# Full 128-row and 128-column TensorE tiles in place of 64-row and 64-column ones, prompt scores three sets ahead in a ring of four PSUM banks, and all transposes of the samples in one bank

### What is the reference?

```
z = rms_norm(h, g_pre_mix) @ w_in                 # one projection, split into the inputs of both head groups
q = (rms_norm(c_q) @ w_uq).reshape(B, S, 8, 128 + 64)
q_nope, q_rope = q[..., :128], q[..., 128:]
q_rope = x * cos + rotate(x) * sin                # rotary, 64 wide
scores = q_lat . c_kv + q_rope . k_rope           # k_rope: one 64-wide key for all 8 heads
o = softmax(scores * scale, chunk-causal mask) @ c_kv
log_a = log_sigmoid(g_lr @ w_ga + b_ga) / 16      # gate of the gated linear attention: 16 inputs and a bias
attn[t, s] = q_t . decay . k_s   (s <= t);  o = attn @ v + (q e^b) @ S0
h += rms_norm(mix @ w_out);  h += rms_norm((silu(f @ w_gate) * (f @ w_up)) @ w_down);  h += sigmoid(h @ w_ple_gate) * (p @ w_ple)
```

### What does the change do?

Every stationary tile with fewer than 128 rows or columns that the prompt's work and most of the samples' work use is filled up to 128 by 128, the missing rows with zeros:

- L342: `onef` gets 128 rows, 127 of them zero. L575: `kgT[64:128]` is set to one (before: 64 to 95), `WGA` to zero around its 17 rows, and the contraction runs over all 128 rows. POOL waits for the memsets ahead of the load of `w_ga`.
- L622, L623: one 128x128 matmul per head (the part that was left out is computed and not read).
- L1093, L1096: the weight is laid out as 256 columns per head, so that one group of four matmuls gives the 64 rotary outputs in partitions 0 to 63 and the swapped ones in 64 to 127. DVE multiplies both at once with a 128-row table, and adds the halves.
- L1292, L1349, L1341: contraction over 128 rows. For this `q_ropeT[64:128]` (POOL), `krT_r[i][64:128]` (POOL, three), `kgT[64:128]` and `q_m[64:128]` (DVE) are set to zero. L1359 keeps its 64 rows.
- The ring has four banks (PS[0], PS[1], PS[2], PS[6]), scores run three sets ahead, and all transposes go to PS[5], so each waits for the copy of the one before it.

```
-            e.memset(onef, 1.0).then_inc(s_init, 1)
-            e.memset(kgT[64:96, :], 1.0).then_inc(s_init, 1)
+            e.memset(onef, 0.0).then_inc(s_init, 1)
+            e.memset(WGA, 0.0).then_inc(s_init, 1)
+            e.memset(kgT[64:128, :], 1.0).then_inc(s_init, 1)
+            e.wait_ge(s_init, 2)
+            e.memset(onef[0:1, :], 1.0).then_inc(s_init, 1)
...
-                e.matmul(PS[3][0:T, :], lhsT=kgT[64:81, s * 128:s * 128 + T], rhs=WGA[64:81, :], start=True, stop=True,
+                e.matmul(PS[3][0:T, :], lhsT=kgT[:, s * 128:s * 128 + T], rhs=WGA, start=True, stop=True,
...
-                    e.matmul(PS[5][:, c + 64:c + 128], lhsT=kT, rhs=qT[:, 64:128], start=h == 0, stop=True, skip_group_check=True)
-                    i = e.matmul(PS[5][0:64, c:c + 64], lhsT=kT[:, 0:64], rhs=qT[:, 0:64], start=False, stop=True,
+                    i = e.matmul(PS[5][:, h * 128:(h + 1) * 128], lhsT=kT, rhs=qT, start=h == 0, stop=True,
...
             e.wait_ge(s_p, p_at[("q", 16)] + 1)
             e.dma_start(out=WUQ, in_=w_uq_t.rearrange("p (k n) -> p k n", k=4)).then_inc(s_wuq, 16)
+            e.wait_ge(s_p, p_at[("r", 23)] + 1)
+            e.memset(q_ropeT[64:128], 0.0).then_inc(s_init, 1)
...
-                for c in range(4):
-                    e.matmul(px, lhsT=WUQ[:, c, h * 192 + 128:h * 192 + 192], rhs=c_qnT[:, c, t0:t0 + N], start=c == 0,
-                             stop=c == 3, skip_group_check=True)
-                for c in range(4):
-                    i = e.matmul(pxr, lhsT=WUQ[:, c, 1536 + h * 64:1600 + h * 64], rhs=c_qnT[:, c, t0:t0 + N], start=c == 0,
-                                 stop=c == 3, skip_group_check=True)
+                for c in range(4):
+                    i = e.matmul(PS[4 + n % 2 * 2][:, 0:N], lhsT=WUQ[:, c, h * 256 + 128:h * 256 + 256], rhs=c_qnT[:, c, t0:t0 + N],
+                                 start=c == 0, stop=c == 3, skip_group_check=True)
...
-                dve_step(e.tensor_tensor(out=ta[0:64, 0:N], in0=px, in1=ROPQ[0:64, 0, t0:t0 + N], op=ALU.mult))
-                k = dve_step(e.tensor_tensor(out=tb[0:64, 0:N], in0=pxr, in1=ROPQ[0:64, 1, t0:t0 + N], op=ALU.mult))
+                k = dve_step(e.tensor_tensor(out=ta[:, 0:N], in0=PS[4 + n % 2 * 2][:, 0:N], in1=ROPQ[:, t0:t0 + N], op=ALU.mult))
...
+                    for i in range(3):
+                        e.memset(krT_r[i][64:128, :], 0.0).then_inc(s_init, 1)
...
-                e.matmul(PS[v % 3][:, lo:512], lhsT=kgT[0:64, ks], rhs=q_ropeT[0:64, h, q_cols(a, s)], start=False,
+                e.matmul(SC[v % 4][:, lo:512], lhsT=kgT[:, ks], rhs=q_ropeT[:, h, q_cols(a, s)], start=False,
...
-                if u >= 2:
-                    trans_ready(e, u - 2)
+                if u >= 1:
+                    trans_ready(e, u - 1)
...
-                        e.matmul(PS[v % 3], lhsT=q_m[0:64, q, :], rhs=krT_r[c % 3][0:64, :], start=False, stop=True,
+                        e.matmul(SC[v % 4], lhsT=q_m[:, q, :], rhs=krT_r[c % 3], start=False, stop=True,
...
-                if t + 2 < NS:
-                    scores(t + 2)
+                if t + 3 < NS:
+                    scores(t + 3)
                 pv(t)
...
+            e.memset(q_m[64:128], 0.0).then_inc(s_qm, 1)
+            e.memset(kgT[64:128, :], 0.0).then_inc(s_qm, 1)
             e.wait_ge(s_qlat, 5)
             e.tensor_copy(out=ckvn[0:64, :], in_=PSB[2][0:64, 0:512]).then_inc(s_qm, 1)
```

More of the change, by code:

```diff
@@ L963, in build_program @@
         sgb_r = [hole(0, i * 2048, (512,), F32) for i in range(2)]
-        ta_r = [[A.at(t_at + x * 4096 + i * 2048, (512,), F32) for i in range(2)] for x in range(2)]
+        ta_r = [A.at(t_at + i * 2048, (512,), F32) for i in range(2)]
         rsq = lnv
@@ L1200, in build_program @@
         n_alpha = lambda g: g - g // 9
-        ring_use = [("ex", 0, k) for k in range(8)] + [("sc", 0), ("sc", 1)]
+        ring_use = [("ex", 0, k) for k in range(8)] + [("sc", 0), ("sc", 1), ("sc", 2)]
         tr_use = []
         for t, (a, s) in enumerate(SETS):
-            if t + 2 < NS:
-                ring_use.append(("sc", t + 2))
+            if t + 3 < NS:
+                ring_use.append(("sc", t + 3))
             if expand_after(a, s) is not None:
@@ L1229, in ring_free @@
         def ring_free(e, v):
[L1230 removed]
+            if v < 4:
                 return
[L1232 removed]
+            k = ring_use[v - 4]
             if k[0] == "sc":
@@ L1338, in sample_step @@
                         for c in range(4):
-                            e.matmul(PS[v % 3][:, 0:16], lhsT=q_s[:, c, q, :], rhs=ckvT[:, c, new], start=c == 0, stop=False,
+                            e.matmul(SC[v % 4][:, 0:16], lhsT=q_s[:, c, q, :], rhs=ckvT[:, c, new], start=c == 0, stop=False,
                                      skip_group_check=True)
-                        e.matmul(PS[v % 3][:, 0:16], lhsT=q_m[0:64, q, :], rhs=kgT[0:64, new], start=False, stop=True,
+                        e.matmul(SC[v % 4][:, 0:16], lhsT=q_m[:, q, :], rhs=kgT[:, new], start=False, stop=True,
                                  skip_group_check=True).then_inc(s_ssc, 1)
@@ L1392, in c_pe @@
             e.wait_ge(s_wuv, 32)
-            e.wait_ge(s_qm, 3)
+            e.wait_ge(s_qm, 5)
+            e.wait_ge(s_init, 8)
             for k in range(8):
                 expand(0, k)
-            scores(0)
-            scores(1)
+            for t in range(3):
+                scores(t)
             e.wait_ge(s_qs, 4)
+            e.wait_ge(s_init, 11)
             for t, (a, s) in enumerate(SETS):
-                if t + 2 < NS:
-                    scores(t + 2)
+                if t + 3 < NS:
+                    scores(t + 3)
                 pv(t)
@@ L1409, in trans_out @@
             k = tr_use[u]
-            bank = PSB[5 + u % 2]
+            bank = PSB[5]
             if k[0] == "OT":
@@ L1474, in c_act @@
                 k_copy(0, k)
-            exp_set(0)
-            exp_set(1)
+            for t in range(3):
+                exp_set(t)
             for t, (a, s) in enumerate(SETS):
-                if t + 2 < NS:
-                    exp_set(t + 2)
+                if t + 3 < NS:
+                    exp_set(t + 3)
                 if s == 8 * (a % 2) + 7:
@@ L1564, in c_dve @@
                 v_copy(0, k)
-            mask_set(0)
-            mask_set(1)
+            for t in range(3):
+                mask_set(t)
             for t, (a, s) in enumerate(SETS):
-                if t + 2 < NS:
-                    mask_set(t + 2)
+                if t + 3 < NS:
+                    mask_set(t + 3)
                 if a and s == 1:
```

53 lines of the change are left out of this document (25 added, 28 removed).

### What did one profiled run look like?

How to read it: one execution, slowest core, us unless ns; L and a number is a source line. 1 busy time by engine, 2 the same in 40 slices (tenths; PEclk the granted TensorE clock), 3 DMA queues, 4 the chain that set the end, 5 groups by cost and what they waited for, 6 DMA issues and landing times.

```text
span 2262.5 us, 35574 instructions; the slowest of 8 cores (2222.5 to 2262.5 us)
## 1 busy us (share of the span) xinstructions
PE 2120.9 (94%) x13510; PEld 1022.5 (45%) x13510; DVE 614.9 (27%) x1437; ACT 610.1 (27%) x1238; POOL 169.2 (7%) x317
## 2 busy tenths in 40 slices
PE   4979999989999999998999999999999999996799
PEld 2644444444443344344454444444444444443244
DVE  2843333345443343213611011011010000004533
ACT  2633454222354554433311011011011111113211
POOL 2000000100011122000010000000000000001000
PEclk9989999999899998999999999999999999998888
DMA  9950011633376686939563444333303343337811
GB/s 169 175 118 11 10 20 20 113 104 56 61 121 104 113 136 99 172 59 229 170 117 70 75 75 75 71 66 69 57 10 56 74 77 70 60 68 165 205 56 60
DMA packets 76932, 205.61 MB, mean 91 GB/s; under 512 B 12879, under 2 KB 21600, under 8 KB 75744
## 3 DMA queue, kind: packets, MB, share of 16 engines
q0 software_dynamic: 45488, 155.33, 40.4%
q1 hardware_dynamic: 31280, 48.01, 6.7%
HBM read 333.30 MB, written 25.31 MB: 159 GB/s over the span
## 4 chain that ended last, share of the span: by engine, by line
PE 85%; DMA 8%; DVE 3%; ACT 2%; issue 2%; POOL 0%; SPq 0%; DVEq 0%; ACTq 0%; POOLq 0%
PE ps L1767 28%; PE ps L1786 14%; PE ps L566 9%; PE ps L1813 4%; PE ps L1741 4%; DMA arena<-h_dram 3%; PE ps L1073 3%; PE ps L1292 2%; PE ps L1308 2%; DMA arena<-x_t 2%; PE ps L332 2%; PE ps L1290 1%; PE ps L1365 1%; PE ps L1309 1%; PE ps L1274 1%
## 5 line engine op out<-in xcount | busy, mean ns | idle before, releaser
L1767 PE MATMUL ps<-arena 128*128 128x512 bf16 (+1 forms) x4224 | 649.8, 317 | 1.2 <-DVE arena L1944 1.2
L1767 PEld LDWEIGHTS ps<-arena 128*128 128x128 bf16 x4224 | 316.3, 98 | 333.3 <-issue 1.6
L1786 PE MATMUL ps<-arena 128*128 128x512 bf16 (+1 forms) x2112 | 329.7, 317 | 0.0
L1786 PEld LDWEIGHTS ps<-arena 128*128 128x128 bf16 x2112 | 157.3, 98 | 164.2 <-issue 0.2
L566 PE MATMUL ps<-arena 128*128 128x512 bf16 (+1 forms) x960 | 221.4, 386 | 5.2 <-ACT arena L761 3.9
L1953 DVE TENSOR_TENSOR arena<-arena,ps 128x512 bf16<-128x512 f32 (+1 forms) x132 | 66.5, 530 | 548.6 <-ACT arena L1876 548.1
L1876 ACT ACTIVATE arena<-ps 128x512 f32<-128x512 f32 (+1 forms) x132 | 62.5, 474 | 566.0 <-PE ps L1767 565.9
L1813 PE MATMUL ps<-arena 128*128 128x512 bf16 (+1 forms) x768 | 148.0, 355 | 15.9 <-DVE arena L1981 15.9
L1916 DVE SCALAR_TENSOR_TENSOR arena<-arena 128x512 f32<-128x512 f32 (+1 forms) x64 | 48.7, 778 | 392.6 <-ACT arena L1824 392.6
L566 PEld LDWEIGHTS ps<-arena 128*128 128x128 bf16 (+1 forms) x960 | 92.7, 100 | 117.6 <-issue 18.6
L1846 ACT COPY arena<-ps 128x512 f32<-128x512 f32 (+1 forms) x96 | 44.4, 462 | 346.8 <-PE ps L1786 273.1
(11 more groups left out here) (237 smaller groups left out, 1940.9 us busy)
## 6 DMA issues: line engine op xcount, KB each, us to landing
arena<-w_gu_t POOLq DMA_DIRECT2D x88, 512.0 KB, 7.0
arena<-c_ft POOLq DMA_DIRECT2D x32, 512.0 KB, 5.8
arena<-c_tok POOLq DMA_DIRECT2D x32, 512.0 KB, 8.8
arena<-w_down_t POOLq DMA_DIRECT2D x32, 512.0 KB, 6.4
arena<-x_t POOLq DMA_DIRECT2D x16, 512.0 KB, 45.0
arena<-w_out_t POOLq DMA_DIRECT2D x16, 512.0 KB, 20.4
arena<-w_pg_t POOLq DMA_DIRECT2D x16, 512.0 KB, 44.1
y_outT<-arena SPq DMA_DIRECT2D x32, 256.0 KB, 2.0
```

The source lines that it names most:

```text
L1767: i = e.matmul(ps, lhsT=slot(place[t])[:, k, :], rhs=fT[:, k, COL[c]], start=k == 0 and (x == 0 or c != "R"), stop=k == 15, skip_group_che ...
L1786: i = e.matmul(PS[ix % 5][:, 0:WID[c]], lhsT=slot(place[t])[:, k % 16, :], rhs=act[:, k, :], start=k == 0, stop=k == 43, skip_group_check= ...
```

### How long did it take before?

| | |
|---|---|
| time, median of 3 runs | 2245.67 us (2242.57 to 2246.35) |
| time of the profiled execution | 2264.01 us |
| its span on the slowest core (core 4) | 2262.5 us |
| spans of the 8 cores | 2222.5 to 2262.5 us |
| PE busy | 94% of the span |
| DVE, ACT, POOL busy | 27%, 27%, 7% |

### Did it help?

The edit saved 3.1% of the run time.

The changed kernel takes **2174.4 us** (2174.24 and 2174.65; the first is the profiled execution) against 2245.5 for the kernel before, timed beside it. The ratio is 0.969, 95% interval 0.966 to 0.971.

A forecast was written before the change was run, and what follows sets the result against it. PE was taken to bound the kernel, losing about 0.1 at each change of tile shape. The terms summed to -67.4, taking the profiled 2264.0 to 2196.6, times 0.992 giving 2179, range 2165 to 2204.

The forecast's parts named there:

- MLA, sets: 192 prompt score sets in MLA each lose two changes of tile shape: -38.4, with 0.5 taken back for the first sets.
- MLA, sample steps: 36 sample-step score matmuls lose 0.20 each, partly inside PE's wait for transpose copies: -3.0, ends 0 and 7.2.
- The lead: Scores three sets ahead in MLA give exponentials one set (0.87) more room: put at nothing, only keeping the 38.4.
- rival 1: ACT, DVE or cache loads take over in MLA, so half of the 38.4 goes: 2198; chance 0.11.
- One bank for transposes: In MLA's three steps with two transposes, PE's second waits for the first's copy: 3 x 0.6 = +1.8.
- DVE's zeros ahead of MLA: Zeroing `q_m` and `kgT` before the copy PE awaits fills time DVE spent waiting: 0, at worst +0.5.
- Second stage: Attention per own block (7.2) and gates (2.6) lose changes of shape: -8.0, ends 6 and 9.8.
- Queries: A full query head goes from 2.81 to 1.73 on PE, 17.3, plus 2.5 at the 64-column heads: -19.8.
- POOL's memset: Filling 8704 elements takes 7.5 to 11.6 ahead of three weight loads, with cover of 3 to 8: 0.
- rival 2: POOL's memset is slow, 2.6 times DVE's rate or more, delaying the weight loads: 2183; chance 0.05.
- 3: Rival: the 0.1 belongs to something other than tile shape and stays with 128 rows: 2232; chance 0.03.
- 4: Rival: denser MLA brings granted clock 0.81 early, slowing MLA and the stages behind it: about 2292; chance 0.04.

The follow-up runs named there:

- Experiment 1: Changed kernel with the second score matmul of the 192 prompt sets contracting over 64 rows again: 2214.9 us, ratio 0.987 to the kernel before.
- experiment 8: Changed kernel with the sample steps' two rope score matmuls over 64 rows again: 2174.5 us, ratio 0.970 to the kernel before.
- experiment 5: Kernel before with only the four-bank ring, scores three sets ahead and one bank for transposes, all tiles as before: 2245.1 us, ratio 1.000.
- experiment 4: Changed kernel, full tiles kept, with three banks, scores two sets ahead and two transpose banks again: 2177.7 us, ratio 0.971 to the kernel before.
- experiment 7: Changed kernel with the second stage's small tiles back (17-row gate, attention block as 128 and 64 columns): 2180.5 us, ratio 0.973 to the kernel before.
- experiment 9: Changed kernel with POOL's memset of the rope queries' upper 64 partitions done three times: 2182.3 us, ratio 0.972 to the kernel before.
- experiments 1 and 3: The latter: changed kernel, 64-row second score matmuls, sets scored in pairs ahead of even sets: 2194.8 us, ratio 0.977 to the kernel before.

### Why was the prediction right, and where it was off?

The time (2174.4 for 2179) and its mechanism held: changes of tile shape on PE, paid in full since PE sets the end. Step by step:

- *MLA, sets*: forecast -38.4, and +0.5 for the first sets. Experiment 1 gives -39.3. The first sets' wait for ACT is as before (1.1 against 1.0), so the +0.5 was not there.
- *MLA, sample steps*: forecast -3.0 between 0 and 7.2; experiment 8 gives -2.0. The reason held: the wait for the copy swallows most of it.
- *The lead*: taken as worth nothing. It is worth what the one bank costs with the old tiles (experiment 5), and with full tiles 3.5 more than that (experiment 4). The argument in rival 1, that a faster PE might run into ACT, was right about a place it did not name: an expansion that needs the bank of a sample's exponential.
- *One bank for transposes*: forecast 3 x 0.6 = +1.8. This term was mis-sized. (That all of it counts held: from the first transpose to the next set, the three double steps take 4.98, 5.56 and 5.48 on core 4 of the changed kernel, and 4.45 each in experiment 4.) From the first transposes to the second PE loses 2.96 in the changed kernel against 0.36 in experiment 4, so +2.6. I had read the one double step of the earlier trace rows, where DVE was idle. In the two others the short copy stands behind DVE's copy of a pass's output, as here:

```profile
725.31 0.24 PE L1317 MATMUL ps<-arena 128*64 128x128 bf16 x1
725.55 0.69 DVE L1511 COPY arena<-ps 128x512 f32<-128x512 f32 x1 [1.37 <-PE ps L1310]
726.16 0.20 DVE L1524 COPY arena<-ps 64x128 bf16<-64x128 bf16 x1
726.51 0.38 PE L1317 MATMUL ps<-arena 128*128 128x128 bf16 x4 [0.96 <-DVE arena L1524]
```

- *DVE's zeros ahead of MLA*: forecast 0, at worst +0.5; measured 3.97 - 3.24 = +0.7 on core 4 and +0.9 in the median. Their durations were right (0.48 and 1.82). What I left out are the gaps of 0.16 and 0.39 that stand ahead of them as issue time, and 0.1 more from the copy's end to PE's start. Also, on cores whose PE came sooner to the transposes that the copy reads, DVE's wait for them was shorter before, and so the cover: the stretch was 2.2 on the quickest core. MLA's terms then add up: 339.4 + 0 (lead and bank) - 2.0 - 39.3 + 0.9 = 299.0, for 299.3 measured.
- *That MLA came out within 1.1 of its forecast is in part luck.* The bank was 0.8 dearer and the zeros 0.9 dearer than forecast, and the samples brought 1.0 less. Against that the lead, put at nothing, gave all of the bank's 2.6 back, the sets brought 0.9 more, and the first sets' 0.5 was not there.
- *Second stage*: forecast -8.0 between 6 and 9.8; the stages give -8.7, experiment 7 7.8.
- *Queries*: forecast -19.8, measured -19.1 (-18.9 alone). A head is 1.73 as worked out. The difference lies in the tail of 64-column heads, still paced by DVE.
- *POOL's memset*: forecast 0 with a duration of 7.5 to 11.6 and a cover of 3 to 8. It takes 7.35, the cover is 9.5, and experiment 9 shows that beyond it the time is paid. 8704 elements in 7.35 are 0.84 ns each, DVE's rate here (0.86), so rival 2 falls. The 2.6 cycles an element that I took from the Trainium skill ("GPSIMD Engine Reference", section 3.1) stand there for `tensor_tensor`, an operation with two inputs. The memset has none, and carrying the figure over to it was my mistake; the measurement decides.
- *Latents*: forecast -0.5, measured -1.2; no experiment took it apart. Other runs with the changed code in this stage gave 144.1 to 145.8, two with the old 146.0.
- *The scaling by 0.992* was right in size and wrong in kind. The 18 between the profiled execution and the median were one stage of two cores: in the last stage cores 4 and 5 ran at a granted 0.81 (core 4 in the earlier trace rows), and their part from L1813 on took 175 and 177 where the median was 156. The difference had nothing to do with the stages that were scaled.
- *Rivals.* 1: no exponential or cache load took MLA over. 2: falls by the memset's 7.35. 3: falls by experiments 1 and 3. 4: the granted clock was 0.98 over the 1015 of feed-forward and 0.99 in the last stage. The Trainium skill ("TensorE: Matmul & The Clock Gate", section on the HAM clock gate) has dense matmuls on three cores of a die at 13/16 for as long as they last. The profile of the changed kernel does not agree: all eight cores went through the 1015 at 0.98 or 0.99. In the profile of the kernel before two cores alone had 0.81, and only in the last stage.

The rule that experiments 1 and 3 measure is a price of 0.10 for each change of shape, and none between two tiles of one shape; the rows of the second stage have some 0.11 for 64 columns (1.12 - 0.22 over eight changes) and 0.10 for leaving 17 rows. The Trainium skill ("TensorEngine Tiling", Key Properties) says that a change of tiling mode drains TensorE. The runs agree in that the price goes by the change and not by the tile; the draining itself no row shows.

### What carries over to other kernels?

Where PE sets the end, read matmuls from start to start and look for pairs of neighbours whose tiles differ in shape: each change costs 0.10 here, as much as 240 columns. Neither busy time nor PE's own list of waits shows it, but the list of PEld's does: 191 waits of L1292 for "issue" in the kernel before. Fill the small tile up with zeros where a memset or a load fits under cover, and if that can't be, group the small tiles, but then look up which bank each of the grouped ones asks for, and what stands ahead of its release on the releasing engine. When the tiles are done, ask what PE waits for in the steps between: bringing the transposes forward by a `pv` (0.43) and, where there is one, an expansion (0.86) was worth almost half of what the tiles were worth in the same stage.

### What did the runs show of the hardware?

- PE's half-clock spells differ between cores of one run: in the changed kernel, MLA took 294.3 and 294.6 on cores 1 and 2, and 298.9 to 299.5 on the six others, with the same waits. The two had 10 at granted 0.5, the others 19 to 20.
- With PE waiting 10.8 for a weight inside such a spell it lasted 20.5 instead of 10.2 (core 4, experiment 9). PE was busy in it for the same 8.2 and 8.1.
- The weights of a tile are loaded 0.2 ahead of their matmul when the tile before it has the same shape; at a change of shape the load starts with its matmul and lies open for 0.10.
- A memset costs POOL and DVE the same here: 0.84 and 0.86 ns an element of a partition.
- A transfer of 1 MB issued by POOL landed 17.9 to 23.4 after its issue in the changed kernel and experiment 9, when two others were ahead of it.
